# Feed-forward forms moved between VectorE and Pool at the two ends of each layer

## Chip, cores and metric

One core of one Trainium2 chip. The metric is the device time of one launch in microseconds (us), the median of several runs.

## The reference

Two decoder layers on 1024 tokens of width 1024, float32. What matters here is each layer's feed-forward part and what follows it:

```
f = (silu(x @ w_gate) * (x @ w_up)) @ w_down       # 1024 -> 2816 -> 1024
h = h + rms_norm(f, ffn_post_g[i])
gate = sigmoid(rms_norm(h, ple_norm_g[i]) @ w_ple_gate[i])
h = h + (p[i] @ w_ple_proj[i]) * gate
```

## The kernel before

Every product is made in three passes over a high and a low part of each operand (hi*hi, lo*hi, hi*lo), and the feed-forward products are Strassen-Winograd products of 2 x 2 blocks, seven products (A11, S3, S2, A12, S1, A22, S4) in place of eight. Before each product one engine makes the sums of blocks ("forms"), ScalarE makes the high part, and VectorE or Pool subtracts it to get the low part. The 2816 hidden columns are worked in 11 groups of 2 tiles (t = 0, 1); the down products of a group come in two halves (h = 0, 1, four token tiles each), beside the next group's products, or alone after the last group. TensorE's down products are added into H by VectorE, 12 adds for each half; the banks are shared, so a half starts only when the adds of the half before are done. Each engine runs its own program in order, and semaphores join them. After the last group the output tiles are squared (ScalarE), their root is taken (Pool), and they are scaled and added to the residual (VectorE), ahead of the per-layer-embedding product.

Of the kernel before, what the change touches and what calls it, by code (L numbers as in the profile page):

```python
# [22 lines left out]
P = 128  # L23
F32 = mybir.dt.float32
# [28 lines left out]
ORDER_FIRST = ("A11", "A12", "S3", "S2", "S1", "A22", "S4")  # L53

# [35 lines left out]
def trunk(nc, I, out):  # L90
    ctx = ExitStack()
    with ctx:
# [58 lines left out]
        def at(kib, *tensors):  # L151
# [29 lines left out]
                   at(178, ("d_ac_raw", [P, 2, 2 * P], F32)), at(182, ("s4_raw", FORM, F32)),  # L181
                   at(24, ("o_first_hi", [P, KD, P], F32R), ("o_first_lo", [P, KD, P], F32R)),
# [396 lines left out]
        def pool_normed(dve, i, p):  # L579
# [4 lines left out]
            else:  # L584
# [14 lines left out]
        m7, act_late = Z["m7"], ACT_LATE  # L599
# [5 lines left out]
        ab_hi, ab_lo, ab_raw = Z["d_ab_hi"], Z["d_ab_lo"], Z["d_ab_raw"]  # L605
        ac_hi, ac_lo, ac_raw = Z["d_ac_hi"], Z["d_ac_lo"], Z["d_ac_raw"]
        s4_hi, s4_lo, s4_raw = Z["d_s4_hi"], Z["d_s4_lo"], Z["d_s4_raw"]
        DA = {"A11": (ab_hi[:, 0, :], ab_lo[:, 0, :]), "A12": (ab_hi[:, 1, :], ab_lo[:, 1, :]),
              "S2": (ab_hi[:, 2, :], ab_lo[:, 2, :]), "A22": (ab_hi[:, 3, :], ab_lo[:, 3, :]),
              "S3": (ac_hi[:, 0, :], ac_lo[:, 0, :]), "S1": (ac_hi[:, 1, :], ac_lo[:, 1, :]),  # L610
              "S4": (s4_hi[:, :], s4_lo[:, :])}
# [19 lines left out]
            "up0": sem_c("ffn_up0_done"), "up1": sem_c("ffn_up1_done"), "act": sem_c("ffn_act_done"),  # L631
            "d_sum": sem("ffn_act_form_summed"), "d_hi": sem("ffn_act_form_hi_done"), "d_form": sem("ffn_act_form_ready"),
# [28 lines left out]
        def nth(name, L, g, t):  # L661

            order = ORDER_FIRST if is_first(g, t) else ORDER
            return 1 + 7 * tau(L, g, t) + order.index(name) + 1

        def ready(name, L, g, t):


            early, late = ("A11", "S3", "S2"), ("A12", "S1", "A22", "S4")
            vector, pool = 1 + L * (7 * GROUPS + 4), 1 + L * (7 * GROUPS - 4)  # L670
            if is_first(g, t):
                return F["form"]["vector"], vector + ORDER_FIRST.index(name) + 1
            if t == 1:
                return ((F["form"]["pool"], pool + 7 * g + early.index(name) + 1) if name in early else
                        (F["form"]["vector"], vector + 7 * (g + 1) + late.index(name) + 1))
            return ((F["form"]["vector"], vector + 7 * g + 4 + early.index(name) + 1) if name in early else
                    (F["form"]["pool"], pool + 7 * g - 4 + late.index(name) + 1))

        def summed(name, L, g, t):

            early = ("S3", "S1", "S2")
            vector, pool = 1 + L * (4 * GROUPS - 3), 1 + L * (4 * GROUPS + 3)
            if is_first(g, t):
                return F["form_sum"]["pool"], pool + SUMS.index(name) + 1
            if t == 1:
                return ((F["form_sum"]["pool"], pool + 4 * g + 4 + early.index(name) + 1) if name in early else
                        (F["form_sum"]["vector"], vector + 4 * g + 1))
            return ((F["form_sum"]["vector"], vector + 4 * g - 3 + early.index(name) + 1) if name in early else
                    (F["form_sum"]["pool"], pool + 4 * g + 4))
# [88 lines left out]
        def ffn_pe_tile(pe, L, g, t):  # L778
# [13 lines left out]
            pe.wait_ge(F["copied"], nth_copy(2, L, g, t))  # L792
            ffn_product(pe, "S1", L, g, t)
            if t == 0:
                ffn_pe_down(pe, L, g - 1, 1, (g, t))
            ffn_product(pe, "A22", L, g, t)
# [3 lines left out]
        def ffn_pe_down(pe, L, g, h, beside, during=None):  # L800

            u = half_of(L, g, h)
            for name, j, bank in DOWN:
                if (name, j) == ("S3", 0):
                    pe.wait_ge(F["wd"], 4 * (GROUPS * L + g + 1))
                    pe.wait_ge(F["summed"], SUMMED * (u + 1))
                    pe.wait_ge(F["d_form"], 4 * u + 1)
                if (name, j) == ("A11", 0):
                    pe.wait_ge(F["d_form"], 4 * u + 2)
                if (name, j) == ("A11", 1):  # L810
                    pe.wait_ge(F["copied"], nth_copy(1, L, *beside))
                if (name, j) == ("S2", 0):
                    pe.wait_ge(F["d_form"], 4 * u + 3)
                if (name, j) == ("S4", 0):
                    pe.wait_ge(F["d_form"], 4 * u + 4)
# [8 lines left out]
                a = [x[:, rows_] for x in DA[name]]  # L824
# [29 lines left out]
        def d_his(act, L, g, h):  # L854

            u = half_of(L, g, h)
            act.wait_ge(F["d_sum"], 4 * u + 2)
            act.activation(ac_hi[:, :, :], ac_raw[:, :, :], ACT.Copy).then_inc(F["d_hi"], 1)
            a1 = ab_raw[:, 0:2, :] if h == 0 else act_late[:, :, 0:QUARTER]
            act.activation(ab_hi[:, 0:2, :], a1, ACT.Copy).then_inc(F["d_hi"], 1)  # L860
            act.wait_ge(F["d_sum"], 4 * u + 3)
            if h == 0:
                act.activation(ab_hi[:, 2:4, :], ab_raw[:, 2:4, :], ACT.Copy).then_inc(F["d_hi"], 1)
            else:
                act.activation(ab_hi[:, 2, :], ab_raw[:, 2, :], ACT.Copy)
                act.activation(ab_hi[:, 3, :], act_late[:, 1, QUARTER:], ACT.Copy).then_inc(F["d_hi"], 1)
            act.wait_ge(F["d_sum"], 4 * u + 4)
            act.activation(s4_hi[:, :], s4_raw[:, :], ACT.Copy).then_inc(F["d_hi"], 1)
# [140 lines left out]
        def ffn_pool(pool, L, g):  # L1009

            n = (g, 1)
            if not is_first(g, 0):
                form_sum(pool, "S4", L, g, 0)
                for name in ("A12", "S1"):
                    form_lo(pool, name, L, g, 0)
            form_sum(pool, "S3", L, *n)
            if not is_first(g, 0):
                for name in ("A22", "S4"):
                    form_lo(pool, name, L, g, 0)
# [30 lines left out]
        def form_lo(eng, name, L, g, t):  # L1050
            eng.wait_ge(F["form_hi"], nth(name, L, g, t))
# [5 lines left out]
        def up_second_half(dve, L, g, t):  # L1057
# [4 lines left out]
            if not isinstance(g, int) or g > 0:  # L1062
                dve.wait_ge(F["d_form"], 4 * half_of(L, g, 0))
            dve.tensor_tensor(act_late[:, t, :], ps[:, 1, :], m7[:, :], ALU.add).then_inc(F["up1"], 1)

        def up_first_half(dve, L, g, t):
            dve.wait_ge(F["product"], nth("A22", L, g, t))
            dve.wait_ge(F["copied"], nth_copy(1, L, g, t))
            dve.tensor_tensor(m7[:, :], ps[:, 2, :], m7[:, :], ALU.add).then_inc(F["up0"], 1)

        def times_up(dve, L, g, t, h):
# [3 lines left out]
            if h == 0:  # L1075
                a = ab_raw[:, t:t + 3:2, :]
                dve.tensor_tensor(a, quarters(m7[:, :]), a, ALU.mult).then_inc(F["act"], 1)
# [4 lines left out]
        def d_sums(dve, L, g, h):  # L1082

            u = half_of(L, g, h)
            if h == 0:
                a11, a12, a21, a22 = [ab_raw[:, k, :] for k in range(4)]
            else:
                a11, a12, a21, a22 = [act_late[:, t, q * QUARTER:(q + 1) * QUARTER] for q in range(2) for t in range(2)]
            s3, s1, s2 = ac_raw[:, 0, :], ac_raw[:, 1, :], ab_raw[:, 2, :]
            dve.wait_ge(F["act"], 1 + 2 * tau(L, g, 1) + h + 1)  # L1090
            dve.wait_ge(F["down"], PRODUCTS * (u + 1))
            dve.tensor_tensor(s3, a11, a21, ALU.subtract).then_inc(F["d_sum"], 1)
            dve.tensor_tensor(s1, a21, a22, ALU.add).then_inc(F["d_sum"], 1)
            dve.wait_ge(F["d_sum"], 4 * u + 2)
            dve.tensor_tensor(s2, a22, s3, ALU.subtract).then_inc(F["d_sum"], 1)
            dve.wait_ge(F["d_sum"], 4 * u + 3)
            dve.tensor_tensor(s4_raw[:, :], a12, s2, ALU.subtract).then_inc(F["d_sum"], 1)

        def d_los(dve, L, g, h):
            u = half_of(L, g, h)  # L1100
            dve.wait_ge(F["d_sum"], 4 * u + 4)
            dve.wait_ge(F["d_hi"], 4 * u + 1)
            dve.tensor_tensor(ac_lo[:, :, :], ac_raw[:, :, :], ac_hi[:, :, :].bitcast(F32), ALU.subtract
                              ).then_inc(F["d_form"], 1)
            dve.wait_ge(F["d_hi"], 4 * u + 2)
            a1 = ab_raw[:, 0:2, :] if h == 0 else act_late[:, :, 0:QUARTER]
            dve.tensor_tensor(ab_lo[:, 0:2, :], a1, ab_hi[:, 0:2, :].bitcast(F32), ALU.subtract).then_inc(F["d_form"], 1)
            dve.wait_ge(F["d_hi"], 4 * u + 3)
            if h == 0:
                dve.tensor_tensor(ab_lo[:, 2:4, :], ab_raw[:, 2:4, :], ab_hi[:, 2:4, :].bitcast(F32), ALU.subtract  # L1110
                                  ).then_inc(F["d_form"], 1)
            else:
                dve.tensor_tensor(ab_lo[:, 2, :], ab_raw[:, 2, :], ab_hi[:, 2, :].bitcast(F32), ALU.subtract)
                dve.tensor_tensor(ab_lo[:, 3, :], act_late[:, 1, QUARTER:], ab_hi[:, 3, :].bitcast(F32), ALU.subtract
                                  ).then_inc(F["d_form"], 1)
            dve.wait_ge(F["d_hi"], 4 * u + 4)
            dve.tensor_tensor(s4_lo[:, :], s4_raw[:, :], s4_hi[:, :].bitcast(F32), ALU.subtract).then_inc(F["d_form"], 1)
# [16 lines left out]
        def ffn_dve_first(dve, L):  # L1134
# [21 lines left out]
            form_lo(dve, "S4", L, g, t)  # L1156
            up_second_half(dve, L, g, t)
            up_first_half(dve, L, g, t)
# [1091 lines left out]
```

## Time and profile before

| | before |
|---|---|
| median of 3 runs | 2027.38 us (2023.78 to 2027.74) |
| profiled execution | 2021.04 us |
| its span | 2019.2 us |
| TensorE busy | 1929.9 us, 96% |
| VectorE, ScalarE, Pool busy | 71%, 45%, 24% |
| second layer: first half of the last down products | from 1866.01 us |
| second layer: second half | from 1879.00 us |
| one matmul of 128x512, usual; the next five after 1879.00 us | 0.39 us; 0.63 us |
| second layer: last add into H of that half ends | 1896.05 us |

The times in the span are those of the profiled execution. TensorE's waits count in full only where no other engine's chain would have ended later; so they are read together with what VectorE does at the same time.

### The profile page before, as it was taken

The numbers are of one execution on the slowest core, as the hardware profiler recorded it, in microseconds if no ns is written. First come the engines' busy times: TensorE is split into PE (matmuls) and PEld (weight loads), VectorE is DVE, ScalarE is ACT, GpSimd is POOL, SyncE is SP. The second block draws the span as 40 slices with busy tenths as digits, with TensorE's granted clock in tenths as the row PEclk, the third lists the DMA queues.
The fourth block names the chain that finished last, engine by engine and source line by source line (L and its number), as shares of the span: only waits on it lengthen the run. The fifth ranks groups of instructions, "written<-read, shape, count | busy, mean of one in ns | idle before, by whom it ended". The sixth has DMA issues, their size and how long they took to land.

```text
span 2019.2 us, 28697 instructions
## 1 busy us (share of the span) xinstructions
PE 1929.9 (96%) x9150; PEld 1583.2 (78%) x9150; DVE 1437.8 (71%) x2392; ACT 910.3 (45%) x1734; POOL 474.6 (24%) x458
## 2 busy tenths in 40 slices
PE   6779999999999989999999997999999999999899
PEld 6768888888888868888866686788888888887687
DVE  5877777777777786576578747677777777777863
ACT  4554444444444444343268644444444344443531
POOL 2322222122122201110036322321222222222110
PEclk9899999999999999999999998999999999999999
DMA  5233232323332350221000112333322223335201
GB/s 195 85 106 92 83 94 78 104 90 103 93 93 88 91 195 21 68 109 53 0 12 1 58 48 83 93 101 94 93 89 88 88 83 99 93 104 188 78 19 77
DMA packets 214757, 173.23 MB, mean 86 GB/s; under 512 B 8608, under 2 KB 196384, under 8 KB 214688
## 3 DMA queue, kind: packets, MB, share of 16 engines
q1 hardware_dynamic: 212960, 166.08, 26.1%
q10 hardware_dynamic: 1728, 6.29, 0.9%
q8 instruction: 36, 0.59, 0.1%
q14 instruction: 33, 0.27, 0.0%
HBM read 159.75 MB, written 12.58 MB: 85 GB/s over the span
## 4 chain that ended last, share of the span: by engine, by line
PE 83%; DVE 7%; issue 4%; POOL 2%; DMA 2%; ACT 2%; SPq 0%; DVEq 0%; ACTq 0%; POOLq 0%
PE ps L744 13%; PE ps L745 13%; PE ps L746 13%; PE ps L288 7%; PE ps L290 7%; PE ps L289 7%; PE ps L825 6%; PE ps L827 6%; PE ps L826 6%; POOL probs L1533 1%; DVE ps L1498 1%; PE ps L349 1%; PE ps L1487 1%; PE ps L1541 1%; PE ps L566 1%
## 5 line engine op out<-in xcount | busy, mean ns | idle before, releaser
L1130 DVE TENSOR_TENSOR H<-H,ps 128x512 f32<-128x512 f32 x496 | 328.1, 686 | 113.0 <-PE ps L827 112.1
L1002 POOL TENSOR_TENSOR s_raw<-s_raw,a_raw 128x512 f32<-128x512 f32 x70 | 96.4, 1379 | 753.4 <-DVE s_lo L1054 640.4
L744 PE MATMUL ps<-t_hi,s_hi 128*128 128x512 f32 x528 | 207.6, 393 | 21.2 <-DVE t_lo L1140 14.2
L745 PE MATMUL ps<-t_lo,s_hi 128*128 128x512 f32 x528 | 206.7, 392 | 0.0
L746 PE MATMUL ps<-t_hi,s_lo 128*128 128x512 f32 x528 | 206.4, 391 | 0.0
L897 ACT ACTIVATE m<-ps 128x512 f32<-128x512 f32 x44 | 26.4, 599 | 274.6 <-PE ps L746 274.6
L825 PE MATMUL ps<-wd_hi,d_ab_hi 128*128 128x512 f32 x352 | 138.0, 392 | 2.1 <-ACT ps L842 2.1
L744 PE MATMUL ps<-b_hi,a_hi 128*128 128x512 f32 x352 | 138.2, 392 | 1.3 <-ACT ps L902 1.3
L745 PE MATMUL ps<-b_lo,a_hi 128*128 128x512 f32 x352 | 137.7, 391 | 0.0
L827 PE MATMUL ps<-wd_hi,d_ab_lo 128*128 128x512 f32 x352 | 137.5, 391 | 0.0
L746 PE MATMUL ps<-b_hi,a_lo 128*128 128x512 f32 x352 | 137.4, 390 | 0.0
L826 PE MATMUL ps<-wd_lo,d_ab_hi 128*128 128x512 f32 x352 | 137.4, 390 | 0.0
L744 PEld LDWEIGHTS ps<-t_hi,s_hi 128*128 128x128 f32 x528 | 99.9, 189 | 43.9 <-DVE t_lo L1140 14.7
L746 PEld LDWEIGHTS ps<-t_hi,s_lo 128*128 128x128 f32 x528 | 100.0, 189 | 21.0
L745 PEld LDWEIGHTS ps<-t_lo,s_hi 128*128 128x128 f32 x528 | 100.0, 189 | 20.6
L1054 POOL TENSOR_TENSOR a_lo<-a_raw,a_hi 128x512 fp32r<-128x512 f32 x62 | 83.4, 1345 | 111.9 <-ACT a_hi L875 111.9
L875 ACT ACTIVATE s_hi<-s_raw 128x512 fp32r<-128x512 f32 x132 | 82.9, 628 | 55.9 <-DVE s_raw L1002 50.4
L288 PE MATMUL ps<-w_ple_gate_hi,xt_hi 128*128 128x512 f32 x256 | 102.5, 400 | 5.4 <-DVE H L1130 5.3
L330 POOL TENSOR_TENSOR small<-small 128x1 f32<-128x1 f32 x56 | 24.4, 435 | 350.1 <-ACT xn L325 274.4
L356 ACT ACTIVATE xt_hi<-ps 128x1024 fp32r<-128x1024 f32 x40 | 41.0, 1025 | 142.8 <-PE ps L349 121.3
L290 PE MATMUL ps<-w_ple_gate_hi,xt_lo 128*128 128x512 f32 x256 | 100.7, 393 | 0.0
L289 PE MATMUL ps<-w_ple_gate_lo,xt_hi 128*128 128x512 f32 x256 | 100.7, 393 | 0.0
(254 smaller groups left out, 5115.9 us busy)
## 6 DMA issues: line engine op xcount, KB each, us to landing
a_raw<-in_w_ff_gate SPq DMA_DIRECT2D x88, 256.0 KB, 2.9
a_raw<-in_w_ff_up SPq DMA_DIRECT2D x88, 256.0 KB, 3.0
s_raw<-in_w_ff_up SPq DMA_DIRECT2D x88, 256.0 KB, 2.9
s_raw<-in_w_ff_gate SPq DMA_DIRECT2D x88, 256.0 KB, 3.0
wd_raw<-in_w_ff_down SPq DMA_DIRECT2D x44, 512.0 KB, 4.4
residual_spill<-H SPq DMA_DIRECT2D x16, 512.0 KB, 2.6
raw<-in_w_ple_gate SPq DMA_DIRECT2D x16, 512.0 KB, 4.8
back<-residual_spill SPq DMA_DIRECT2D x16, 512.0 KB, 6.0
```

Source lines behind the costliest of these rows:

```text
L288: pe.matmul(out_, lhs[0], rhs[0], start=first, stop=False)
L289: pe.matmul(out_, lhs[0], rhs[1], start=False, stop=False)
L290: return pe.matmul(out_, lhs[1], rhs[0], start=False, stop=last)
L744: pe.matmul(ps[:, bank, :], w[0], x[0], start=fresh and k == 0, stop=False, skip_group_check=not fresh)
L745: pe.matmul(ps[:, bank, :], w[0], x[1], start=False, stop=False, skip_group_check=not fresh)
L746: last = pe.matmul(ps[:, bank, :], w[1], x[0], start=False, stop=k == 3, skip_group_check=not fresh)
L825: pe.matmul(ps[:, bank, :], a[0], wd_hi[:, b, :], start=fresh, stop=False, skip_group_check=not fresh)
L826: pe.matmul(ps[:, bank, :], a[0], wd_lo[:, b, :], start=False, stop=False, skip_group_check=not fresh)
L827: pe.matmul(ps[:, bank, :], a[1], wd_hi[:, b, :], start=False, stop=True, skip_group_check=not fresh).then_inc(F["down"], 1)
L1002: eng.tensor_tensor(form_raw(name), W_RAW[name][:, :, :], form_raw(other) if other != "A21" else W_RAW["A21"][:, :, :], op).then_inc(summe ...
L1054: eng.tensor_tensor(W[name][1][:, :, :], form_raw(name), W[name][0][:, :, :].bitcast(F32), ALU.subtract).then_inc(ready(name, L, g, t)[0], 1)
L1130: dve.tensor_tensor(dst, dst, src, ALU.add).then_inc(F["summed"], 1)
```

## The change

- In the last tile of a layer, TensorE runs A22 before S1, with a buffer of its own (`up0_last`) for the first half of the up product.
- The second half's activation forms of the last group go to buffers of their own (`e_...`), are summed and cut by Pool, and have their own semaphores. ScalarE's high parts for them come between its bank copies for the first half.
- VectorE makes the first half's low parts before `times_up` of the second half.
- In the first group, VectorE makes the forms of the second tile that Pool made.
- TensorE's loop over the groups ends one group earlier, and the last group stands behind it. The loads of the residual tiles 0, 1, 6 and 7 come later, and two weight cuts of the next product wait for the end of the down products.

```diff
+ORDER_LAST = ("A11", "S3", "S2", "A12", "A22", "S1", "S4")
...
         def ffn_pe_tile(pe, L, g, t):
...
             pe.wait_ge(F["copied"], nth_copy(2, L, g, t))
+            if is_last(g, t):
+                ffn_product(pe, "A22", L, g, t)
             ffn_product(pe, "S1", L, g, t)
             if t == 0:
                 ffn_pe_down(pe, L, g - 1, 1, (g, t))
-            ffn_product(pe, "A22", L, g, t)
+            if not is_last(g, t):
+                ffn_product(pe, "A22", L, g, t)
             pe.wait_ge(F["up1"], 1 + n + 1)
             ffn_product(pe, "S4", L, g, t)
...
         def ffn_pool(pool, L, g):
             n = (g, 1)
-            if not is_first(g, 0):
-                form_sum(pool, "S4", L, g, 0)
-                for name in ("A12", "S1"):
-                    form_lo(pool, name, L, g, 0)
+            form_sum(pool, "S4", L, g, 0)
+            for name in ("A12", "S1"):
+                form_lo(pool, name, L, g, 0)
             form_sum(pool, "S3", L, *n)
...
     (end of ffn_dve_first)
             form_lo(dve, "S4", L, g, t)
+            n = following(g, t)
+            form_lo(dve, "A11", L, *n)
+            form_sum(dve, "S3", L, *n)
             up_second_half(dve, L, g, t)
+            form_sum(dve, "S1", L, *n)
+            form_sum(dve, "S2", L, *n)
+            for name in ("S3", "S2"):
+                form_lo(dve, name, L, *n)
             up_first_half(dve, L, g, t)
             times_up(dve, L, g, t, 0)
-            n = following(g, t)
-            dve.wait_ge(*ready("S2", L, *n))
             for name in ("A12", "S1"):
                 form_lo(dve, name, L, *n)
...
     (end of ffn_dve_second)
+            if is_last(g, t):
+                up_first_half(dve, L, g, t)
+                times_up(dve, L, g, t, 0)
+                d_sums(dve, L, g, 0, (0, 1))
+                up_second_half(dve, L, g, t)
+                d_sums(dve, L, g, 0, (2, 3))
+                return
             up_second_half(dve, L, g, t)
             up_first_half(dve, L, g, t)
...
     (SyncE, loads of the residual tiles)
-                for name, tiles in (("S2", (4, 5)), ("S1", (0, 1)), ("A22", (2, 3, 6, 7))):
+                for name, tiles in (("S2", (4, 5)), ("A22", (2, 3)), ("S1", (0, 1))):
...
     (Pool, after the groups)
-                ffn_pool(pool, L, 0)
                 with pool.Fori(1, GROUPS - 1) as g:
                     ffn_pool(pool, L, g)
                 ffn_pool(pool, L, GROUPS - 1)
+                d_sums(pool, L, GROUPS - 1, 1)
+                d_los(pool, L, GROUPS - 1, 1)
                 ffn_post_rms(pool, L, 0)
...
     (ScalarE, after the last group)
+                d_his(act, L, last, 0)
                 gate_silu(act, L, last, 1, 1)
-                d_his(act, L, last, 0)
+                row_load(act, post_gain, I["ffn_post_g"][L], post_gain_loaded)
                 for j in range(2):
                     d_copy_first(act, L, last, 0, j)
-                row_load(act, post_gain, I["ffn_post_g"][L], post_gain_loaded)
+                d_his(act, L, last, 1, (0, 1))
                 for j in range(2):
                     d_copy_u(act, L, last, 0, j)
+                d_his(act, L, last, 1, (2, 3))
                 gate_cut(0)
-                d_his(act, L, last, 1)
                 ffn_post_act(act, L, 0)
                 for j in range(2):
                     d_copy_first(act, L, last, 1, j)
-                act.wait_ge(F["d_form"], 4 * half_of(L, GROUPS, 0))
+                act.wait_ge(F["late_form"], 4 * (L + 1))
...
-                for k in range(5, KD):
+                gate_cut(5)
+                act.wait_ge(F["down"], PRODUCTS * (half_of(L, GROUPS, 0) + 1))
+                for k in range(6, KD):
                     gate_cut(k)
-                act.wait_ge(F["down"], PRODUCTS * (half_of(L, GROUPS, 0) + 1))
...
     (VectorE, after the last group)
+                d_los(dve, L, last, 0)
                 times_up(dve, L, last, 1, 1)
-                d_los(dve, L, last, 0)
                 d_adds(dve, L, last, 0)
-                d_sums(dve, L, last, 1)
-                d_los(dve, L, last, 1)
                 ffn_post(dve, L, 0)
                 d_adds(dve, L, last, 1, between=between)
...
     (TensorE)
-                with pe.Fori(1, GROUPS) as g:
+                with pe.Fori(1, last) as g:
                     for t in range(2):
                         ffn_pe_tile(pe, L, g, t)
+                for t in range(2):
+                    ffn_pe_tile(pe, L, last, t)
```

## Rows read from the trace of the kernel before

**Rows 1.** TensorE's waits, 1835 to 1905 us: total us, times, longest us.

```profile
PE ps L825 <- DVE d_ac_lo L1103: 5.3, 2, 3.2
PE ps L288 <- DVE H L1130: 2.7, 1, 2.7
```

**Rows 2.** Timeline, second layer's end: start us, us, what [idle before <-releaser].

```profile
1879.00 0.76 PE L825 MATMUL ps<-wd_hi,d_ac_hi 128*128 128x512 f32 x1 [3.19 <-DVE d_ac_lo L1103]
...
1881.28 1.29 DVE L1236 SCALAR_TENSOR_TENSOR H<-H,small,post_gain 128x1024 f32<-128x1024 f32 x1 [0.82 <-POOL small L1228]
```

**Rows 3.** Timeline of Pool, VectorE, ScalarE and TensorE, first layer's first tiles.

```profile
128.87 1.28 POOL L1054 TENSOR_TENSOR s_lo<-a_raw,s_hi 128x512 fp32r<-128x512 f32 x1
...
130.19 0.69 DVE L1054 TENSOR_TENSOR a_lo<-a_raw,a_hi 128x512 fp32r<-128x512 f32 x1 [3.86 <-POOL s_lo L1054]
...
132.92 2.00 ACT L887 ACTIVATE wd_hi<-wd_raw 128x1024 fp32r<-128x1024 f32 x2 [3.25 <-DVE wd_raw L1035]
...
135.46 0.50 PE L744 MATMUL ps<-t_hi,s_hi 128*128 128x512 f32 x1 [2.79 <-ACT ps L902]
```

More of the change, by code:

```diff
@@ L181, in trunk @@
                    at(178, ("d_ac_raw", [P, 2, 2 * P], F32)), at(182, ("s4_raw", FORM, F32)),
+                   at(62, ("e_s4_hi", [P, 2 * P], F32R), ("e_s4_lo", [P, 2 * P], F32R), ("e_ac_hi", [P, 2, 2 * P], F32R),
+                      ("e_ac_lo", [P, 2, 2 * P], F32R)),
+                   at(63, ("e_s4_raw", [P, 2 * P], F32)), at(66, ("e_ac_raw", [P, 2, 2 * P], F32)),
+                   at(24, ("up0_last", [P, HALF], F32)),
+                   at(156, ("e_ab_hi", [P, 4, 2 * P], F32R), ("e_ab_lo", [P, 4, 2 * P], F32R)),
+                   at(160, ("e_ab_raw", [P, 4, 2 * P], F32)),
                    at(24, ("o_first_hi", [P, KD, P], F32R), ("o_first_lo", [P, KD, P], F32R)),
@@ L598, in trunk, with act_forms @@
         W_RAW = {n: Z[f"{n.lower()}_raw"] for n in ORDER + ("A21",)}
-        m7, act_late = Z["m7"], ACT_LATE
+        m7, up0_last, act_late = Z["m7"], Z["up0_last"], ACT_LATE
         QUARTER = 2 * P
[L605 to L611, printed above, removed]
+        ab_raw, ac_raw, s4_raw = Z["d_ab_raw"], Z["d_ac_raw"], Z["d_s4_raw"]
+        def act_forms(place):
+            ab, ac, s4 = [[Z[f"{place}_{x}_{part}"] for part in ("hi", "lo")] for x in ("ab", "ac", "s4")]
+            return {"A11": [x[:, 0, :] for x in ab], "A12": [x[:, 1, :] for x in ab], "S2": [x[:, 2, :] for x in ab],
+                    "A22": [x[:, 3, :] for x in ab], "S3": [x[:, 0, :] for x in ac], "S1": [x[:, 1, :] for x in ac],
+                    "S4": [x[:, :] for x in s4]}
+        DA, DA_LAST = act_forms("d"), act_forms("e")
         wd_hi, wd_lo, wd_raw = Z["wd_hi"], Z["wd_lo"], Z["wd_raw"]
@@ L631, in trunk @@
             "up0": sem_c("ffn_up0_done"), "up1": sem_c("ffn_up1_done"), "act": sem_c("ffn_act_done"),
+            "late_sum": sem("ffn_last_form_summed"), "late_form": sem("ffn_last_form_ready"),
             "d_sum": sem("ffn_act_form_summed"), "d_hi": sem("ffn_act_form_hi_done"), "d_form": sem("ffn_act_form_ready"),
@@ L661, in nth, with nth_hi @@
         def nth(name, L, g, t):
-            order = ORDER_FIRST if is_first(g, t) else ORDER
+            order = ORDER_FIRST if is_first(g, t) else ORDER_LAST if is_last(g, t) else ORDER
             return 1 + 7 * tau(L, g, t) + order.index(name) + 1
+        def nth_hi(name, L, g, t):
+            return 1 + 7 * tau(L, g, t) + (ORDER_FIRST if is_first(g, t) else ORDER).index(name) + 1
         def ready(name, L, g, t):
             early, late = ("A11", "S3", "S2"), ("A12", "S1", "A22", "S4")
-            vector, pool = 1 + L * (7 * GROUPS + 4), 1 + L * (7 * GROUPS - 4)
+            vector, pool = 1 + L * 7 * (GROUPS + 1), 1 + L * 7 * (GROUPS - 1)
             if is_first(g, t):
@@ L673, in ready @@
             if t == 1:
[L674 to L677, printed above, removed]
+                if name in early and not (isinstance(g, int) and g == 0):
+                    return F["form"]["pool"], pool + 7 * g - 3 + early.index(name) + 1
+                return F["form"]["vector"], vector + 7 * g + 7 + (early + late).index(name) + 1
+            return ((F["form"]["vector"], vector + 7 * g + 7 + early.index(name) + 1) if name in early else
+                    (F["form"]["pool"], pool + 7 * g - 7 + late.index(name) + 1))
         def summed(name, L, g, t):
-            early = ("S3", "S1", "S2")
-            vector, pool = 1 + L * (4 * GROUPS - 3), 1 + L * (4 * GROUPS + 3)
+            vector, pool = 1 + L * 4 * GROUPS, 1 + L * 4 * GROUPS
             if is_first(g, t):
@@ L685, in summed @@
             if t == 1:
[L686 to L689, printed above, removed]
+                if name != "S4" and not (isinstance(g, int) and g == 0):
+                    return F["form_sum"]["pool"], pool + 4 * g + 1 + SUMS.index(name) + 1
+                return F["form_sum"]["vector"], vector + 4 * g + SUMS.index(name) + 1
+            return ((F["form_sum"]["vector"], vector + 4 * g + SUMS.index(name) + 1) if name != "S4" else
+                    (F["form_sum"]["pool"], pool + 4 * g + 1))
         def nth_copy(c, L, g, t):
@@ L800, in ffn_pe_down @@
         def ffn_pe_down(pe, L, g, h, beside, during=None):
-            u = half_of(L, g, h)
+            u, late = half_of(L, g, h), isinstance(g, int) and g == GROUPS - 1 and h == 1
+            formed = (F["late_form"], 4 * L) if late else (F["d_form"], 4 * (u - L))
             for name, j, bank in DOWN:
@@ L806, in ffn_pe_down @@
                     pe.wait_ge(F["summed"], SUMMED * (u + 1))
-                    pe.wait_ge(F["d_form"], 4 * u + 1)
+                    pe.wait_ge(formed[0], formed[1] + 1)
                 if (name, j) == ("A11", 0):
-                    pe.wait_ge(F["d_form"], 4 * u + 2)
+                    pe.wait_ge(formed[0], formed[1] + 2)
                 if (name, j) == ("A11", 1):
@@ L812, in ffn_pe_down @@
                 if (name, j) == ("S2", 0):
-                    pe.wait_ge(F["d_form"], 4 * u + 3)
+                    pe.wait_ge(formed[0], formed[1] + 3)
                 if (name, j) == ("S4", 0):
-                    pe.wait_ge(F["d_form"], 4 * u + 4)
+                    pe.wait_ge(formed[0], formed[1] + 4)
                 if (name, j) in D_COPIED:
@@ L823, in ffn_pe_down @@
                 rows_, b = slice(j * P, (j + 1) * P), DB[name]
-                a = [x[:, rows_] for x in DA[name]]
+                a = [x[:, rows_] for x in (DA_LAST if late else DA)[name]]
                 pe.matmul(ps[:, bank, :], a[0], wd_hi[:, b, :], start=fresh, stop=False, skip_group_check=not fresh)
@@ L852, in quarters, with d_his @@
             return x.rearrange("p (q c) -> p q c", q=2)
[L854 to L868, printed above, removed]
+        def d_his(act, L, g, h, batches=range(4)):
+            u, late = half_of(L, g, h), isinstance(g, int) and g == GROUPS - 1 and h == 1
+            made = (F["late_sum"], 4 * L) if late else (F["d_sum"], 4 * (u - L))
+            ab, ac, s4 = [[Z[f"{'e' if late else 'd'}_{x}_{part}"] for part in ("hi", "raw")] for x in ("ab", "ac", "s4")]
+            for b in batches:
+                act.wait_ge(made[0], made[1] + (2, 2, 3, 4)[b])
+                if b == 0:
+                    act.activation(ac[0][:, :, :], ac[1][:, :, :], ACT.Copy).then_inc(F["d_hi"], 1)
+                if b == 1:
+                    a1 = ab[1][:, 0:2, :] if h == 0 else act_late[:, :, 0:QUARTER]
+                    act.activation(ab[0][:, 0:2, :], a1, ACT.Copy).then_inc(F["d_hi"], 1)
+                if b == 2 and h == 0:
+                    act.activation(ab[0][:, 2:4, :], ab[1][:, 2:4, :], ACT.Copy).then_inc(F["d_hi"], 1)
+                if b == 2 and h == 1:
+                    act.activation(ab[0][:, 2, :], ab[1][:, 2, :], ACT.Copy)
+                    act.activation(ab[0][:, 3, :], act_late[:, 1, QUARTER:], ACT.Copy).then_inc(F["d_hi"], 1)
+                if b == 3:
+                    act.activation(s4[0][:, :], s4[1][:, :], ACT.Copy).then_inc(F["d_hi"], 1)
         def form_hi(act, name, L, g, t):
@@ L1011, in ffn_pool @@
             n = (g, 1)
-            if not is_first(g, 0):
-                form_sum(pool, "S4", L, g, 0)
-                for name in ("A12", "S1"):
-                    form_lo(pool, name, L, g, 0)
+            form_sum(pool, "S4", L, g, 0)
+            for name in ("A12", "S1"):
+                form_lo(pool, name, L, g, 0)
             form_sum(pool, "S3", L, *n)
-            if not is_first(g, 0):
-                for name in ("A22", "S4"):
-                    form_lo(pool, name, L, g, 0)
+            for name in ("A22", "S4"):
+                form_lo(pool, name, L, g, 0)
             form_lo(pool, "A11", L, *n)
@@ L1050, in form_lo @@
         def form_lo(eng, name, L, g, t):
-            eng.wait_ge(F["form_hi"], nth(name, L, g, t))
+            eng.wait_ge(F["form_hi"], nth_hi(name, L, g, t))
             if name == "S3":
@@ L1062, in up_second_half @@
             if not isinstance(g, int) or g > 0:
-                dve.wait_ge(F["d_form"], 4 * half_of(L, g, 0))
+                dve.wait_ge(F["d_form"], 4 * (half_of(L, g, 0) - L))
             dve.tensor_tensor(act_late[:, t, :], ps[:, 1, :], m7[:, :], ALU.add).then_inc(F["up1"], 1)
@@ L1068, in up_first_half @@
             dve.wait_ge(F["copied"], nth_copy(1, L, g, t))
-            dve.tensor_tensor(m7[:, :], ps[:, 2, :], m7[:, :], ALU.add).then_inc(F["up0"], 1)
+            up0 = up0_last if is_last(g, t) else m7
+            dve.tensor_tensor(up0[:, :], ps[:, 2, :], m7[:, :], ALU.add).then_inc(F["up0"], 1)
         def times_up(dve, L, g, t, h):
@@ L1075, in times_up @@
             if h == 0:
-                a = ab_raw[:, t:t + 3:2, :]
-                dve.tensor_tensor(a, quarters(m7[:, :]), a, ALU.mult).then_inc(F["act"], 1)
+                a, up0 = ab_raw[:, t:t + 3:2, :], up0_last if is_last(g, t) else m7
+                dve.tensor_tensor(a, quarters(up0[:, :]), a, ALU.mult).then_inc(F["act"], 1)
             else:
@@ L1080, in times_up, with d_sums @@
                 dve.tensor_tensor(a, m7[:, :], a, ALU.mult).then_inc(F["act"], 1)
-        def d_sums(dve, L, g, h):
-            u = half_of(L, g, h)
+        def d_sums(eng, L, g, h, forms=range(4)):
+            u, late = half_of(L, g, h), isinstance(g, int) and g == GROUPS - 1 and h == 1
+            made, count = (F["late_sum"], 4 * L) if late else (F["d_sum"], 4 * (u - L))
+            ab, ac, s4 = [Z[f"{'e' if late else 'd'}_{x}_raw"] for x in ("ab", "ac", "s4")]
             if h == 0:
-                a11, a12, a21, a22 = [ab_raw[:, k, :] for k in range(4)]
+                a11, a12, a21, a22 = [ab[:, k, :] for k in range(4)]
@@ L1087, in d_sums @@
             else:
                 a11, a12, a21, a22 = [act_late[:, t, q * QUARTER:(q + 1) * QUARTER] for q in range(2) for t in range(2)]
[L1089 to L1108, printed above, removed]
+            s3, s1, s2 = ac[:, 0, :], ac[:, 1, :], ab[:, 2, :]
@@ new lines, in d_sums @@
+            for k in forms:
+                if k == 0:
+                    eng.wait_ge(F["act"], 1 + 2 * tau(L, g, 1) + h + 1)
+                    if not late:
+                        eng.wait_ge(F["down"], PRODUCTS * (u + 1))
+                    eng.tensor_tensor(s3, a11, a21, ALU.subtract).then_inc(made, 1)
+                if k == 1:
+                    eng.tensor_tensor(s1, a21, a22, ALU.add).then_inc(made, 1)
+                if k == 2:
+                    eng.wait_ge(made, count + 2)
+                    eng.tensor_tensor(s2, a22, s3, ALU.subtract).then_inc(made, 1)
+                if k == 3:
+                    eng.wait_ge(made, count + 3)
+                    eng.tensor_tensor(s4[:, :], a12, s2, ALU.subtract).then_inc(made, 1)
@@ new lines, in d_los @@
+        def d_los(eng, L, g, h):
+            u, late = half_of(L, g, h), isinstance(g, int) and g == GROUPS - 1 and h == 1
+            made, count = (F["late_sum"], 4 * L) if late else (F["d_sum"], 4 * (u - L))
+            form = F["late_form" if late else "d_form"]
+            ab, ac, s4 = [[Z[f"{'e' if late else 'd'}_{x}_{part}"] for part in ("hi", "lo", "raw")] for x in ("ab", "ac", "s4")]
+            eng.wait_ge(made, count + 4)
+            eng.wait_ge(F["d_hi"], 4 * u + 1)
+            eng.tensor_tensor(ac[1][:, :, :], ac[2][:, :, :], ac[0][:, :, :].bitcast(F32), ALU.subtract).then_inc(form, 1)
+            eng.wait_ge(F["d_hi"], 4 * u + 2)
+            a1 = ab[2][:, 0:2, :] if h == 0 else act_late[:, :, 0:QUARTER]
+            eng.tensor_tensor(ab[1][:, 0:2, :], a1, ab[0][:, 0:2, :].bitcast(F32), ALU.subtract).then_inc(form, 1)
+            eng.wait_ge(F["d_hi"], 4 * u + 3)
@@ L1109, in d_los @@
             if h == 0:
-                dve.tensor_tensor(ab_lo[:, 2:4, :], ab_raw[:, 2:4, :], ab_hi[:, 2:4, :].bitcast(F32), ALU.subtract
-                                  ).then_inc(F["d_form"], 1)
-            else:
-                dve.tensor_tensor(ab_lo[:, 2, :], ab_raw[:, 2, :], ab_hi[:, 2, :].bitcast(F32), ALU.subtract)
-                dve.tensor_tensor(ab_lo[:, 3, :], act_late[:, 1, QUARTER:], ab_hi[:, 3, :].bitcast(F32), ALU.subtract
-                                  ).then_inc(F["d_form"], 1)
@@ L1116, in d_los @@
-            dve.wait_ge(F["d_hi"], 4 * u + 4)
-            dve.tensor_tensor(s4_lo[:, :], s4_raw[:, :], s4_hi[:, :].bitcast(F32), ALU.subtract).then_inc(F["d_form"], 1)
+                eng.tensor_tensor(ab[1][:, 2:4, :], ab[2][:, 2:4, :], ab[0][:, 2:4, :].bitcast(F32), ALU.subtract
+                                  ).then_inc(form, 1)
+            else:
+                eng.tensor_tensor(ab[1][:, 2, :], ab[2][:, 2, :], ab[0][:, 2, :].bitcast(F32), ALU.subtract)
+                eng.tensor_tensor(ab[1][:, 3, :], act_late[:, 1, QUARTER:], ab[0][:, 3, :].bitcast(F32), ALU.subtract
+                                  ).then_inc(form, 1)
@@ L1119, in d_adds @@
+            eng.wait_ge(F["d_hi"], 4 * u + 4)
+            eng.tensor_tensor(s4[1][:, :], s4[2][:, :], s4[0][:, :].bitcast(F32), ALU.subtract).then_inc(form, 1)
         def d_adds(dve, L, g, h, first_group=False, between=None):
@@ L1199, in ffn_dve_second @@
             times_up(dve, L, g, t, 0)
-            if not is_last(g, t):
-                form_sum(dve, "S1", L, *n)
-                form_sum(dve, "S2", L, *n)
-                form_lo(dve, "S3", L, *n)
+            form_sum(dve, "S1", L, *n)
+            form_sum(dve, "S2", L, *n)
+            form_lo(dve, "S3", L, *n)
             d_sums(dve, L, g, 0)
@@ L1722, in ple_loads @@
                     load_unit(sp, base, KD + k, rows(I["w_ple_proj"][L], k))
+                for j in (6, 7):
+                    load_back(j)
                 with sp.Fori(1, PAIRS) as i:
```

## Prediction

> TensorE bounds the kernel (96% busy), so only its gaps pay, and the change acts on gaps at both ends of each layer's feed-forward part.
>
> The end of a layer: TensorE waits twice for the activation forms of the last down products, 5.3 us in all, 3.2 of them ahead of the second half, and 2.7 us more for the adds into H before the per-layer-embedding product [rows 1]. The adds are the binding chain. VectorE makes the second half's sums and low parts itself and only then scales the first output tile, at 1881.28 [rows 2]. Pool can make the nine forms beneath the first half's 9.6 us of products: at 1.28 us per 512 columns [rows 3] I estimate 8 us, done in time. What is left before the scaling is the last add, one squaring and Pool's small operations, so the scaling should start near 1876.3, 5 us sooner, and the adds and the following product with it. That contains a loss: with A22 first, S4 must wait until VectorE has read S1's bank, about 0.9 us (one 0.69 us operation [rows 3] and its signals), against the 2.1 us wait that goes. The 3.2 us gap and the slow matmul behind it [rows 2] are inside the 5 us, not added to it.
>
> The start: TensorE waits 2.79 us for a copy, which stands behind wd_hi, behind VectorE's wd sums, behind 3.86 us of VectorE waiting for Pool [rows 3]. VectorE now makes those forms itself, in 0.69 instead of 1.28 us each, but has five more operations before the wd sums; I expect 1.4 of the 2.79 us back.
>
> Sum: 2 x (5.0 + 1.4) = 12.8 us. I take off 2 us for VectorE slowed beside Pool and for the loop that TensorE now leaves earlier.
>
> Strongest way to the other side: Pool's forms, queued behind ScalarE's high parts, come after the first half is finished, hold up its second half by 3 us per layer and delay the first tile's scaling, S4's wait stays, and the time is 2034 us.
>
> I predict 2016.5 us, 2011 to 2022.5; faster by over 0.2% 0.87, within 0.2% 0.10, slower 0.03.

## The result, and the profile after

The changed kernel is faster by more than was forecast, and its time lies outside the range.

| | before | after |
|---|---|---|
| median, first comparison | 2027.56 us (2023.78 to 2030.60, 4 runs) | 2008.26 us (2006.58 to 2011.52, 4 runs) |
| ratio, with 95% interval | | 0.9908 (0.9886 to 0.9929) |
| profiled execution | 2021.04 us | 2009.32 us |
| its span | 2019.2 us | 2007.5 us |
| TensorE's mean granted clock | 0.989 | 0.987 |

By the medians that is 19.3 us; by the two profiled executions it is only 11.7 us. The profiled execution of before ran 6.5 us under the median of its other runs; that of after ran 1.1 us over its own.

TensorE's waits in the whole trace of after (total us, times, longest us). In it L848 is the down product, L763 the feed-forward product, L295 the product behind the feed-forward part:

```profile
PE ps L295 <- DVE H L1166: 5.4, 2, 2.7
...
PE ps L763 <- ACT ps L929: 4.0, 4, 1.4
...
PE ps L848 <- ACT ps L865: 1.7, 2, 0.8
PE ps L848 <- issue: 1.7, 2, 0.8
PE ps L763 <- DVE act_late L1089: 1.6, 2, 0.8
```

The wait for the activation forms [rows 1] is gone. The wait for the adds into H [rows 1] is as long as before and comes earlier. The wait for the copy [rows 3] is at most 1.4 us, not 2.8. S4's wait for VectorE's read of S1's bank is new, 0.8 us for each layer.

The timeline of after at the second layer's end:

```profile
1855.47 0.50 PE L763 MATMUL ps<-b_hi,s_hi 128*128 128x512 f32 x1 [0.78 <-DVE act_late L1089]
...
1864.69 4.08 DVE L1166 TENSOR_TENSOR H<-H,ps 128x512 f32<-128x512 f32 x6 [0.67 <-PE ps L850]
...
1867.04 0.74 POOL L1153 TENSOR_TENSOR e_s_lo<-e_s_raw,e_s_hi 128x256 fp32r<-128x256 f32 x1
...
1868.88 0.47 PE L848 MATMUL ps<-wd_hi,e_ac_hi 128*128 128x512 f32 x1 [0.82 <-issue]
...
1869.53 1.28 DVE L1283 SCALAR_TENSOR_TENSOR H<-H,small,post_gain 128x1024 f32<-128x1024 f32 x1 [0.76 <-POOL small L1275]
```

Pool's last form is done at 1867.78 us, 1.1 us ahead of the product that needs the first of them. The second half starts 0.1 us after the last add of the first (1868.77), with a matmul of 0.47 us and not 0.76 us, and VectorE scales the first tile 0.76 us after that add. In the trace of before that distance was 4.74 us.

The same trace at the first layer's start, where [rows 3] stood:

```profile
126.76 0.69 DVE L1029 TENSOR_TENSOR s_raw<-s_raw,a_raw 128x512 f32<-128x512 f32 x1 [2.13 <-DMA s_raw<-in_w_ff_up]
...
130.96 0.68 DVE L1079 TENSOR_TENSOR a_lo<-a_raw,a_hi 128x512 fp32r<-128x512 f32 x1
...
133.68 2.01 ACT L914 ACTIVATE wd_hi<-wd_raw 128x1024 fp32r<-128x1024 f32 x2 [1.95 <-DVE wd_raw L1060]
...
136.22 0.50 PE L763 MATMUL ps<-t_hi,s_hi 128*128 128x512 f32 x1 [1.36 <-ACT ps L929]
```

The first of these rows shows what now holds VectorE up there: it waits 2.13 us for the load of a weight block before it can sum the next form. From there to the wd sums it has no other idle time. In eight of the ten layers traced with these starts this wait was 2.0 to 2.4 us.

### The profile page after: what moved, and what is told of

It reads as the page before. It is cut to its first block, busy times and chain, and to the rows that moved or that the text cites. A ratio compares the mean times of both kernels' runs of the same rounds, so it can differ in the third digit from the quotient of the medians.

```text
span 2007.5 us, 28637 instructions
## 1 busy us (share of the span) xinstructions
PE 1929.0 (96%) x9150; PEld 1582.9 (79%) x9150; DVE 1436.1 (72%) x2386; ACT 909.6 (45%) x1734; POOL 472.3 (24%) x464
## 4 chain that ended last, share of the span: by engine, by line
PE 86%; DVE 7%; POOL 2%; issue 2%; ACT 1%; DMA 1%; SPq 0%; DVEq 0%; ACTq 0%; POOLq 0%
PE ps L763 14%; PE ps L765 14%; PE ps L764 14%; PE ps L295 7%; PE ps L297 7%; PE ps L296 7%; PE ps L849 6%; PE ps L848 6%; PE ps L850 6%; POOL probs L1580 1%; DVE ps L1545 1%; PE ps L356 1%; PE ps L1534 1%; PE ps L1588 1%; PE ps L573 1%
## 5 line engine op out<-in xcount | busy, mean ns | idle before, releaser
L1166 DVE TENSOR_TENSOR H<-H,ps 128x512 f32<-128x512 f32 x496 | 328.0, 686 | 112.8 <-PE ps L850 112.0
L1029 POOL TENSOR_TENSOR s_raw<-s_raw,a_raw 128x512 f32<-128x512 f32 x66 | 91.2, 1383 | 765.8 <-DVE s_lo L1079 664.3
L763 PE MATMUL ps<-t_hi,s_hi 128*128 128x512 f32 x528 | 207.6, 393 | 18.3 <-DVE t_lo L1176 14.2
L763 PE MATMUL ps<-b_hi,a_hi 128*128 128x512 f32 x352 | 138.1, 392 | 1.3 <-ACT ps L929 1.3
L763 PEld LDWEIGHTS ps<-t_hi,s_hi 128*128 128x128 f32 x528 | 100.0, 189 | 41.1 <-DVE t_lo L1176 14.7
L849 PE MATMUL ps<-wd_lo,d_ab_hi 128*128 128x512 f32 x336 | 130.7, 389 | 0.0
L848 PE MATMUL ps<-wd_hi,d_ab_hi 128*128 128x512 f32 x336 | 130.7, 389 | 0.0
L850 PE MATMUL ps<-wd_hi,d_ab_lo 128*128 128x512 f32 x336 | 130.7, 389 | 0.0
L295 PE MATMUL ps<-w_ple_gate_hi,xt_hi 128*128 128x512 f32 x256 | 102.1, 399 | 5.9 <-DVE H L1166 5.4
L337 POOL TENSOR_TENSOR small<-small 128x1 f32<-128x1 f32 x56 | 23.1, 413 | 351.6 <-ACT xn L332 273.5
```

Source lines behind the costliest of these rows:

```text
L295: pe.matmul(out_, lhs[0], rhs[0], start=first, stop=False)
L763: pe.matmul(ps[:, bank, :], w[0], x[0], start=fresh and k == 0, stop=False, skip_group_check=not fresh)
L848: pe.matmul(ps[:, bank, :], a[0], wd_hi[:, b, :], start=fresh, stop=False, skip_group_check=not fresh)
L849: pe.matmul(ps[:, bank, :], a[0], wd_lo[:, b, :], start=False, stop=False, skip_group_check=not fresh)
L850: pe.matmul(ps[:, bank, :], a[1], wd_hi[:, b, :], start=False, stop=True, skip_group_check=not fresh).then_inc(F["down"], 1)
L1029: eng.tensor_tensor(form_raw(name), W_RAW[name][:, :, :], form_raw(other) if other != "A21" else W_RAW["A21"][:, :, :], op).then_inc(summe ...
```

## Experiments

In the comparison of the first four runs the kernel before took 2027.60 us (29 runs), in that of the next three 2024.63 us (17 runs), in the last 2026.36 us (17 runs). Two stretches are measured in every trace. "Main stretch" is from the S3 product behind the 7.1 us wait for t_lo, at the start of a layer, to VectorE's first-half up sum in the last group's first tile; "end" is from there to the first scaling.

**The kernel before, profiled again** (e1, no edit).

> The kernel before, unchanged, profiled again. The profile taken of it first ran 2021.04 us, 6.5 us under the 2027.56 us median of its other runs, while the changed kernel's profiled run (2009.32 us) is within 1.1 us of its median. Theory 1 (the miss is in the state of TensorE's clock, not in the mechanism): the granted clock before the first feed-forward product differs from one execution to the next, and this profile shows a time of 2024 to 2030 us with the extra time ahead of that product (its first t_lo on VectorE was at 108.14 us, now 110 to 116), and the same waits and the same 13 us from the last adds on. Theory 2 (ordinary executions of the kernel before lose about 6 us more in its gaps at the ends of the layers, which its first profile happened to miss): the extra time stands at the down products of the last groups (VectorE's first scaling then later than 11.9 us after the last up0, with more 0.63 us matmuls there). Ratio to before 1.000 by both.

2027.22 us (12 runs), ratio 0.9996 (0.9984 to 1.0009); the profiled execution took 2028.3 us. Both theories missed the place. The first t_lo was at 108.2 us as before, the ends were 39.1 us as before, and 7.1 of the 7.3 us more stood in the second layer's main stretch (595.5 us, not 588.3). Pool and TensorE there, in this trace:

```profile
1256.72 6.60 POOL L1002 TENSOR_TENSOR s_raw<-s_raw,a_raw 128x512 f32<-128x512 f32 x1 [10.95 <-DVE s_lo L1054]
1258.70 0.69 DVE L1054 TENSOR_TENSOR s_lo<-s_raw,s_hi 128x512 fp32r<-128x512 f32 x1
...
1265.05 0.76 PE L744 MATMUL ps<-t_hi,s_hi 128*128 128x512 f32 x1 [3.72 <-issue]
...
1284.34 0.50 PE L744 MATMUL ps<-t_hi,s_hi 128*128 128x512 f32 x1 [2.32 <-ACT ps L902]
```

The first profile has, at the same places:

```profile
1256.73 3.22 POOL L1002 TENSOR_TENSOR s_raw<-s_raw,a_raw 128x512 f32<-128x512 f32 x1 [10.22 <-DVE s_lo L1054]
1258.71 1.78 DVE L1054 TENSOR_TENSOR s_lo<-s_raw,s_hi 128x512 fp32r<-128x512 f32 x1
...
1261.94 0.47 PE L744 MATMUL ps<-t_hi,s_hi 128*128 128x512 f32 x1 [0.72 <-issue]
```

The same sum on Pool lasted 6.60 us in place of 3.22 us; TensorE waited 3.7 us for what hangs on it, and its clock fell. In the first profile one VectorE operation of 0.69 us took 1.78 us beside the sum; in this one it took 0.69 us, and the sum the longer time.

**Only the ends of the layers changed** (e2): the changed kernel, with

```diff
         def ffn_pool(pool, L, g):
-            form_sum(pool, "S4", L, g, 0)
+            if not is_first(g, 0):
+                form_sum(pool, "S4", L, g, 0)
...
     (end of ffn_dve_first)
-            form_lo(dve, "A11", L, *n)
-            form_sum(dve, "S3", L, *n)
             up_second_half(dve, L, g, t)
-            form_sum(dve, "S1", L, *n)
-            form_sum(dve, "S2", L, *n)
-            for name in ("S3", "S2"):
-                form_lo(dve, name, L, *n)
...
                 ffn_pool_first(pool, L)
+                ffn_pool(pool, L, 0)
```

> The changed kernel with the first group's forms back on Pool; the ends of the layers are as changed. The two profiles give 5.3 us for each layer's end. Theory 1: 2 x 5.3 = 10.6 us less than before, ratio 0.9948 (0.994 to 0.9955); TensorE waits 2.8 us for the copy again. Theory 2: the ends hide about 3 us more for each layer, 16 to 17 us less than before, ratio 0.992.

2016.34 us (9 runs), ratio 0.9949 (0.9932 to 0.9965): by the ratio 10.3 us, as theory 1 said. The ends are 33.85 and 33.84 us, against 39.06 and 39.10: 5.2 us each. But the main stretches are 591.5 and 591.6 us, 3.1 and 3.3 longer than in the first profile of before, though the wait for the copy is the same. In the row of this trace behind that wait the matmul takes 0.80 us, and not 0.50 as in [rows 3]:

```profile
136.00 0.80 PE L760 MATMUL ps<-t_hi,s_hi 128*128 128x512 f32 x1 [2.73 <-ACT ps L926]
```

**Only the starts of the layers changed** (e3): the kernel before with the opposite edit, VectorE making the forms.

> The kernel before with only VectorE making the forms of the first group's second tile. The profiles give 1.43 us of TensorE's wait for the copy for each layer. Theory 1: 2.8 us less than before, ratio 0.9986 (0.998 to 0.9993). Rival: the start is where the extra time of ordinary executions stands (Pool and VectorE running together), and the ratio is 0.996 or lower. Theory 2 expects as theory 1.

2022.98 us (12 runs), ratio 0.9983 (0.9971 to 0.9995). The main stretches are 586.9 and 587.2 us. The ends are 40.69 us in both layers, 1.6 longer than before's. The timeline of this trace at the first half of the down products shows why:

```profile
1864.38 0.47 PE L828 MATMUL ps<-wd_hi,d_ac_hi 128*128 128x512 f32 x1 [2.11 <-DVE d_ac_lo L1104]
1864.69 0.39 PE L829 MATMUL ps<-wd_lo,d_ac_hi 128*128 128x512 f32 x1
1864.91 0.47 PE L830 MATMUL ps<-wd_hi,d_ac_lo 128*128 128x512 f32 x1
1865.19 0.63 PE L828 MATMUL ps<-wd_hi,d_ab_hi 128*128 128x512 f32 x1
```

The wait of 2.11 us is before's, but the clock falls behind it, which it did in no other trace. A part of the gain is lost again there.

**The forms back on VectorE** (e4): the changed kernel, with

```diff
     (Pool)
-                d_sums(pool, L, GROUPS - 1, 1)
-                d_los(pool, L, GROUPS - 1, 1)
...
     (ScalarE)
-                d_his(act, L, last, 1, (0, 1))
                 for j in range(2):
                     d_copy_u(act, L, last, 0, j)
-                d_his(act, L, last, 1, (2, 3))
                 gate_cut(0)
+                d_his(act, L, last, 1)
...
     (VectorE)
                 d_adds(dve, L, last, 0)
+                d_sums(dve, L, last, 1)
+                d_los(dve, L, last, 1)
                 ffn_post(dve, L, 0)
```

> The changed kernel with the last group's second-half activation forms back on VectorE after the first half's adds (their own buffers kept, ScalarE's high parts behind the bank copies again); A22 still ahead of S1. VectorE then has 4.0 us more between the first half's last add and the first scaling (4.74 us before, 0.76 us in the changed kernel). Theory 1: 2 x 4.0 = 8 us slower than the changed kernel, 5.4 us less than before, ratio 0.9973 (0.9965 to 0.998); TensorE waits about 3 us for the forms again. If instead most of the gain at the end comes from TensorE's order (A22 ahead of S1), it stays within 4 us of the changed kernel. Theory 2: as theory 1, or nearer to before where the 3 us wait is what lowers the clock.

2018.99 us (9 runs), ratio 0.9955 (0.9940 to 0.9971). The ends are 37.83 and 37.82 us: 4.0 above the changed kernel, 1.25 under before. So of the 5.25 us for each layer's end, 4.0 are VectorE's nine forms. The other 1.25 are what is left: the order of A22 and S1 together with VectorE's low parts ahead of `times_up`, which no run parts. The median lies nearer to the changed kernel's than the profile of before led me to expect (9.1 us under before, not 5.4), and its own profiled execution (2027.1 us), the slowest of its nine, had Pool's sum at 6.60 us in both layers: its main stretches are 592.4 and 592.5 us, 5.4 more than the changed kernel's, with waits for the copy of only 0.9 and 1.3 us and no fallen clock behind them.

**The changed kernel again** (e5, no edit).

> The changed kernel, unchanged, with more runs on the chip of this comparison. Theory A (few runs): Pool's sum for S4 of the first tile lasts 3.22 us in some executions and 6.60 us in others, in each layer by itself, and the four runs of the changed kernel had mostly the short one; with more runs its median is 2011 to 2014 us, with some at 2013 and 2019, ratio 0.993 to 0.9945, the sum of the two parts. Theory B (a further effect of the whole change, for instance that VectorE's new order in the first tile makes the long sum rarer): the median stays at 2007 to 2009 us, ratio 0.9905.

2008.26 us (2006.81 to 2009.57, 5 runs), ratio 0.9914 (0.9901 to 0.9926). Theory A is out: nine runs of it in all lie between 2006.6 and 2011.5 us. By the medians of this comparison the change is worth 16.4 us, by the ratio 17.4 us, against 19.3 us in the first.

**S4's sum of the first tile on VectorE, in both kernels** (e6, e7). The edit, with the counts of the semaphores moved to match:

```diff
         def ffn_pool_first(pool, L):
-            for name in SUMS:
+            for name in SUMS[:3]:
                 form_sum(pool, name, L, 0, 0)
...
     (ffn_dve_first)
             form_lo(dve, "S2", L, g, t)
+            form_sum(dve, "S4", L, g, t)
```

> The kernel before with one sum moved: S4 of each layer's first tile is summed by VectorE (0.69 us, right after S2's low part) and not by Pool (3.22 or 6.60 us). If that sum is what spreads the times of the kernel before (2022 to 2034 us in 29 runs), the executions at 2026 to 2034 us go and the median falls to 2020 to 2022 us, ratio 0.997; TensorE's wait before S4 stays under 1 us in both layers. If it is not, the median moves by less than 1.5 us and the spread of 12 us stays.

> The same move in the changed kernel. Theory A: with the sum off Pool in both kernels they differ by the mechanisms alone, 13 to 14 us: 2006 to 2008 us, ratio to before 0.990, ratio to the kernel before with the same move 0.993. Theory B: the difference between the two with the move stays at 18 to 19 us, so 2002 to 2003 us.

Before with it: 2025.58 us (2019.32 to 2027.81, 12 runs), ratio 1.000 (0.9991 to 1.0009). After with it: 2008.06 us (5 runs), ratio 0.9915 (0.9902 to 0.9928). Pool's long sum is therefore not what makes the median of before. The two medians differ by 17.5 us. Those of the kernels without the move differ by 16.4 us in the same comparison (17.4 us by the ratio). So theory A, 13 to 14 us, is out, and theory B, 18 to 19 us, was nearer, though not met. The trace of before with the move has the fallen clock behind the wait for the copy in both layers:

```profile
135.44 0.79 PE L745 MATMUL ps<-t_hi,s_hi 128*128 128x512 f32 x1 [2.74 <-ACT ps L903]
...
1282.16 0.79 PE L745 MATMUL ps<-t_hi,s_hi 128*128 128x512 f32 x1 [2.79 <-ACT ps L903]
```

The windows of the same trace at these waits (the second holds the wait itself), whose seventh value is the granted clock (after the window, its length and the busy times):

```profile
136.00:145.00 9.00, 9.00 (x30) 7.14 (x29) 7.25 (x9) 4.59 (x8) 0.00 (x0) 0.70 0.31 87
...
1279.00:1290.00 11.00, 8.21 (x24) 6.18 (x23) 9.07 (x12) 6.73 (x10) 0.00 (x0) 0.69 0.22 63
```

In the first profile of before the same stretches have 1.00:

```profile
136.00:145.00 9.00, 9.00 (x41) 7.44 (x40) 7.79 (x10) 4.78 (x8) 0.00 (x0) 1.00 0.41 117
...
1279.00:1290.00 11.00, 11.00 (x49) 9.08 (x49) 7.80 (x10) 5.13 (x9) 0.00 (x0) 1.00 0.41 119
```

TensorE is busy throughout 136 to 145 us in both, but the window holds 30 matmuls in one and 41 in the other.

**The wait for the copy filled with matmuls** (e8): the kernel before, with

```diff
     (ffn_pe_tile)
+            if isinstance(g, int) and g == 0 and t == 1:
+                pe.wait_ge(*ready("S2", L, g, t))
+                for _ in range(10):
+                    ffn_pe_prime(pe, "S2", 4)
             pe.wait_ge(F["copied"], nth_copy(0, L, g, t))
             ffn_product(pe, "S2", L, g, t)
```

> The kernel before, with ten extra matmuls (128x512, about 2.3 us, into a bank that nobody reads) on TensorE in each layer's first group, second tile, once S2 is ready and ahead of the wait for the copy. Pool's forms and the copy's time stay as they were. Theory C (the idle wait lets the clock fall, 3 us per layer in most executions, beside the wait's own 1.4 us that the change took back): no matmul of 0.80 us and no clock fall behind that wait, the stretch from the first S3 product to the last group's first up product is 588.3 us in both layers, median 2 to 6 us under before, ratio 0.997 to 0.999. Rival (Pool's forms or the order on VectorE cost the time, not the idleness): the stretch stays at 591.4 us in some layers and the ratio is 1.000 or above.

2022.83 us (12 runs), ratio 0.9983 (0.9972 to 0.9994): ten useless matmuls in each layer make the kernel 3.5 us faster (1.2 to 5.7 us by the interval). In its trace the product still starts at 135.3 us, but at the upper clock, and the main stretches are 588.4 and 589.0 us:

```profile
132.40 2.43 PE L752 MATMUL ps<-t_hi,s_hi 128*128 128x512 f32 x10
135.29 0.50 PE L744 MATMUL ps<-t_hi,s_hi 128*128 128x512 f32 x1 [0.46 <-ACT ps L906]
...
1275.72 2.43 PE L752 MATMUL ps<-t_hi,s_hi 128*128 128x512 f32 x10
1279.20 0.50 PE L744 MATMUL ps<-t_hi,s_hi 128*128 128x512 f32 x1 [1.06 <-ACT ps L906]
```

All the traces together, both layers each, in us (every value is a difference of two starts, but for the first column, which is the start of that S3 product in the first layer):

| kernel | first S3 product | main stretches | ends |
|---|---|---|---|
| before, first profile | 110.5 | 588.3, 588.3 | 39.1, 39.1 |
| before again | 110.5 | 588.4, 595.5 | 39.1, 39.1 |
| before, S4's sum moved | 110.4 | 591.2, 591.6 | 39.1, 39.2 |
| before, wait filled | 110.3 | 588.4, 589.0 | 39.1, 39.1 |
| starts only | 110.4 | 586.9, 587.2 | 40.7, 40.7 |
| ends only | 110.8 | 591.5, 591.6 | 33.8, 33.8 |
| changed, forms on VectorE | 113.0 | 592.4, 592.5 | 37.8, 37.8 |
| changed | 112.8 | 586.9, 587.0 | 33.8, 33.8 |
| changed again | 112.8 | 586.7, 587.1 | 33.8, 33.8 |
| changed, S4's sum moved | 113.0 | 586.8, 587.1 | 33.8, 33.8 |

## Why the prediction was wrong in its size

**What made the kernel faster.** It went from 2027.56 to 2008.26 us, ratio 0.9908 (0.9886 to 0.9929), and in a second comparison from 2024.63 to 2008.26 us, 0.9914 (0.9901 to 0.9926). The main cause is at the two layers' ends. Pool makes the last second-half activation forms while TensorE and VectorE work on the first half, and A22 ahead of S1 lets the first half's forms start earlier; VectorE's first scaling then comes 5.25 us sooner in each layer, 10.5 us in all. With the ends changed alone the kernel took 2016.34 us, 10.3 us less than before by its ratio of 0.9949 (0.9932 to 0.9965). The rest comes from the starts. TensorE's wait of 2.8 us for a copy, in each layer's first group, became 1.2 to 1.4 us. That gives 1.4 us in each layer, and it ends a loss that the first profile of before did not show: around the 2.8 us wait TensorE's granted clock falls to half (1.2 GHz, not 2.4), in five of the eight traced layers that had a wait of 2.3 to 2.8 us there. In the kernel before with one sum moved to VectorE, 9 and 11 us around the end of that wait show 0.70 and 0.69 of full clock. In the four layers where nothing else was lost the layer's main part, from the first feed-forward S3 product to the last group, took 2.9 to 3.3 us more.

**The end of the layer: right.** The forecast was that the scaling would come 5 us sooner, 10 us for both layers; the traces give 5.25 us in each. It had put S4's new wait at about 0.9 us; it is 0.8 us. The forms on Pool were to be done in time; they took 7.8 us (8 had been estimated) and were done with 1.1 us to spare. With these forms alone put back on VectorE each layer's end became 4.0 us longer, so 1.25 of the 5.25 us are left for TensorE's new order and for VectorE making the first half's low parts earlier, which were not run apart. The slow matmuls behind the old 3.2 us gap were inside the 5 us, as forecast: the whole stretch shrank by 5.25 us and no more.

**The start of the layer: right in the profile, wrong in the runs.** The step that failed is the term of the sum "I expect 1.4 of the 2.79 us back". The two profiles do show 1.4 us, but as the price of that wait in ordinary executions the term was too small: it priced the wait by its length alone and put the clock behind it at nothing. Timed executions of the kernel before ran up to 13 us above the execution that I read, and I took the profile's single execution for the usual one. It had the clock at its upper level behind that wait in both layers. In another trace of the kernel before, with one sum (S4's of each layer's first tile) moved from Pool to VectorE and the time unchanged (ratio 1.000), the clock was 0.70 and 0.69 in the stretch behind the wait, and the layer's main part took 591.2 and 591.6 us and not 588.3. With the shorter wait it took 586.7 to 587.2 us in eight of ten layers traced; in the other two it took 592.4 and 592.5 us, and there the clock did not fall at that wait, but one sum on Pool had taken 6.60 us. So the shorter wait is worth 1.4 or about 4.5 us for each layer, depending on the clock. That the profiles came out at just 1.4 us is in part luck: no working led to that number. It counted five more operations on VectorE where the change adds six, and it left out that VectorE then waits 2.0 to 2.4 us for the load of a weight block, and has no idle time from there to the work that the copy stands behind.

**That it is idleness and not Pool's forms** was shown with ten useless matmuls in that wait: Pool's forms and the copy stayed, the clock did not fall in either layer of its trace, and the kernel before took 3.5 us less (2022.83 against 2026.36 us, ratio 0.9983, 0.9972 to 0.9994). The trace alone would not show it, since the clock stayed up in three layers without these matmuls too; the time does, with an interval that leaves out 1. The Trainium skill, page "TensorE: Matmul & The Clock Gate", section "What's actually happening", says that the clock is halved by a monitor of recent activity whose phase is not tied to the kernel's start, so that the same kernel is caught differently in different runs. The traces agree: waits of 2.7 to 2.8 us left the clock at 1.00 in three layers and brought it to 0.7 in the two of the kernel before with the sum moved.

**The ledger of an execution with the clock fallen.** Take the kernels before and after with that one sum moved, whose spans are 2025.2 and 2008.0 us, 17.2 us apart: main parts of the layers 4.45 + 4.55 us less, ends 5.26 + 5.37 us less, the stretch ahead of the first S3 product 2.60 us more, together 17.0 us. The medians of the two are 17.5 us apart. By the first profiles the same sum is 1.5 + 1.3 + 5.2 + 5.3 - 2.3 = 11.0 of the 11.7 us. The forecast of 12.8 less 2 fits that pair.

For an ordinary execution the clock's share can only be estimated. The ends gave 10.5 us, the shorter waits 2.8 us, the clock behind them 3.5 us by the kernel with the wait filled, and 2.3 us were lost ahead of the first S3 product: together 14.5 us. Measured were 17.4 us by the second comparison's ratio (15.0 to 20.0) and 18.7 us by the first's (14.4 to 23.1). With the clock fallen in both layers of every execution the sum would be near 17 us. How often it falls was not counted, so some 3 us of the gain stay unassigned.

**The 2 us that I took off** were right in size and wrong in reason. Nothing at the ends or in the loop cost that much; but the whole change starts its first feed-forward S3 product at 112.8 us, not 110.5. The granted clock at 17 to 28 us and 54 to 62 us was 0.53 and 0.57 in both traces of the changed kernel and 1.00 in that of before. Every engine runs the same instructions in the same order up to there in both. All four traces of kernels with VectorE's new starts and the new order at the ends together have it; the six others, with one part of the change or none, do not. What brings it about is open.

**The parts do not add up to the whole.** The ends alone gave 10.3 us and the starts alone 3.4 (ratio 0.9983, 0.9971 to 0.9995), 13.8 against 17.4 us for both in the second comparison. The intervals would allow it to be chance. The traces offer a reason, seen in one execution only: with the starts alone changed the clock fell once more at each end (40.7 us, not 39.1), 3.2 us which the full change cannot lose, since that gap is gone. Against that, the full change loses the 2.3 to 2.6 us ahead of the first S3 product, which neither part alone does. So the reason is not shown.

**A loss that is not the cause.** Pool's sum for S4 of the first tile took 3.22 us in most traces and 6.60 us in three layers of 16, beside VectorE's 2.29 us operations. In those three TensorE waited 3.7 to 4.2 us in place of 0.7 us, with a fallen clock behind it, and the main part of the layer took 5.4 us more in two of them and 7.1 us in the third. With this sum on VectorE the median of before did not move (ratio 1.000, 0.9991 to 1.0009). So it explains single executions, as one at 2028.3 us, and not the 17 to 19 us. The page "SBUF — State Buffer" of the Trainium skill, section "SBUF: two separate sides", says that VectorE's operations on two SBUF inputs and GpSimd's exclude each other for whole instructions (GpSimd is Pool here). The traces agree: where the sum took 3.22 us, VectorE's next operation took 1.78 us and not 0.69, and where the sum took 6.60 us, that operation took 0.69 us.

## What to carry to other kernels

Before a wait of TensorE is priced by its length, compare the time of the profiled execution with the other runs: if it lies under all of them, the profile shows a lucky execution, and waits near 3 us may cost twice their length in the others. Work of a late stage whose inputs are ready early should go to the engine that is idle under the stage before, in buffers of its own; it is worth what it takes off the engine that ends last, not its own length. Where a wait can't be removed, a few matmuls into an unused bank can be cheaper than idling.

## What the hardware showed that I had not expected

- Ten useless matmuls (2.43 us) in a 2.8 us wait made the kernel 3.5 us faster.
- A wait of 2.3 to 2.8 us at the same place left the clock up in some layers and brought it down in others, from 588.3 to about 591.5 us for the same work. A wait of 0.9 to 1.4 us never did, in ten layers.
- A 128x512 sum on Pool took 1.3 us, but that of S4 in the first tile 3.22 or 6.60 us, by which of Pool and VectorE went ahead (VectorE's operation beside it took 1.78 or 0.69 us).
- With the whole change, which leaves the instructions of the first 108 us as they were, the clock was at half from 17 to 27 us, and once more at 55 us, in all four traces, and in none of the six others. It cost 2.3 to 2.6 us and is unexplained.
